# Gate matrices kept in DRAM by reading round instead of by token batch, in a hybrid decoder layer's dense expert stage

## The diff under test

The DRAM copy of the gates is laid out by reading round: for each of 16 rounds, 128 partitions by 1,984 numbers (15 batches of 128, then 64 for the samples). A round is read by one transfer of 128 rows of 7,936 bytes. Before, it was two transfers, one with 1,920 rows of 512 bytes and one with 128 rows of 256 bytes. A batch is now written as 2,048 rows of 512 bytes (before, 128 rows of 8,192 bytes), and the samples as 2,048 rows of 256 bytes (before, 128 rows of 4,096 bytes). The samples' gates are read into the end of the gate buffer, and their own buffer and DRAM tensor are gone.

```diff
-        gts, at = carve(at, 2, EG * TS)
...
-        gd = dram("gates", (NBATCH, P, D))
-        gd8 = dram("gates8", (P, P * TS))
+        GW = NBATCH * P + EG * TS
+        gd = dram("gates", (EN, P, GW))
...
             if k == 0:
-                dve.wait_ge(s_gt[r % 2], 32 * (r // 2 + 1))
+                dve.wait_ge(s_gt[r % 2], 16 * (r // 2 + 1))
...
-                dve.tensor_tensor(w, w, gts[:, r % 2, :].rearrange("p (j t) -> p j t", t=TS), ALU.mult).then_inc(s_w, 1)
+                dve.tensor_tensor(w, w, gate[r % 2][:, NBATCH * P:GW].rearrange("p (j t) -> p j t", t=TS), ALU.mult).then_inc(s_w, 1)
...
             if n < NBATCH and q % 4 == 3:
                 act.wait_ge(s_gev, q + 1)
-                act.dma_start(gd[n], gate[n % 2]).then_inc(s_gw[n % 2], 16)
+                act.dma_start(gd[:, :, n * P:(n + 1) * P].rearrange("r p c -> p r c"),
+                              gate[n % 2].rearrange("p (r c) -> p r c", c=P)).then_inc(s_gw[n % 2], 16)
             if q == NQ - 1:
                 act.wait_ge(s_gev, q + 1)
-                act.dma_start(gd8, gate[n % 2][:, 0:P * TS]).then_inc(s_gw[n % 2], 16)
+                act.dma_start(gd[:, :, NBATCH * P:GW].rearrange("r p c -> p r c"),
+                              gate[n % 2][:, 0:P * TS].rearrange("p (r c) -> p r c", c=EG * TS)).then_inc(s_gw[n % 2], 16)
...
-            sp.dma_start(gate[r % 2][:, 0:NBATCH * P].rearrange("p (b n) -> p b n", n=P),
-                         gd[:, :, r * P:(r + 1) * P].rearrange("b p n -> p b n")).then_inc(s_gt[r % 2], 16)
-            sp.dma_start(gts[:, r % 2, :], gd8[:, r * EG * TS:(r + 1) * EG * TS]).then_inc(s_gt[r % 2], 16)
+            sp.dma_start(gate[r % 2][:, 0:GW], gd[r]).then_inc(s_gt[r % 2], 16)
```

## What the kernel has to compute

```python
def peer(t, wq, keys, u_tab, v_tab):
    ...
        fs, fi = lax.top_k(cand.reshape(P_BLOCK, P_HEADS, P_TOPK * P_TOPK), P_TOPK)
        eid = jnp.take_along_axis(cid.reshape(...), fi, axis=-1)
        g = jax.nn.softmax(fs, axis=-1)
        act = jax.nn.gelu(jnp.einsum('td,thkd->thk', tb, u_tab[eid]).astype(F32), approximate=False)
        w = (g * act).astype(tb.dtype)
        return jnp.einsum('thk,thkd->td', w, v_tab[eid])
```

## Where the time went without the edit

| what | before |
|---|---|
| time, median of 3 (lowest to highest) | 3527.83 us (3520.11 to 3530.85) |
| span of the profiled execution (it has no separate time of its own) | 3524.7 us |
| PE / VectorE / GpSimd / ScalarE busy | 3247.4 / 2218.1 / 1024.3 / 542.5 us |
| PE busy in 2100 to 2500, 2500 to 3000, 3000 to 3520 us | 392.30, 497.68, 519.67 us |
| DMA share and granted clock, 1680 to 1900 us | 0.85 and 0.87 |
| chain that ended last | PE 68%, DVE 14%, DMA 9%, issue 3%, ACT 3%, SPq 2% |

### One profiled run, no edit

The page is one execution under the profiler, slowest core; times in us unless marked ns, Lnnn a source line. Parts: engine busy times, 40 slices in busy tenths (PEclk is TensorE's granted clock), DMA queues, the critical chain, the costliest instruction groups (busy, mean ns, idle before and its releaser), DMA issues.

```text
span 3524.7 us, 41022 instructions
## 1 busy us (share of the span) xinstructions
PE 3247.4 (92%) x15778; PEld 2804.6 (80%) x15778; DVE 2218.1 (63%) x3796; ACT 542.5 (15%) x1301; POOL 1024.3 (29%) x688
## 2 busy tenths in 40 slices
PE   8989889998998987669976999999999999999999
PEld 6866668877777766457866888999999989999998
DVE  2234654177885976689987985655556565655654
ACT  2221210202231310212665000000000000000000
POOL 0102210001331333421322242444444244444431
PEclk9999999999998999799987999999999999999999
DMA  4538774437895989775889899999999999999996
GB/s 180 195 102 313 277 289 155 160 137 275 349 406 210 399 351 413 285 301 195 341 311 331 305 384 412 388 391 403 394 401 388 382 407 406 390 396 392 388 386 260
DMA packets 226259, 1131.91 MB, mean 321 GB/s; under 512 B 25106, under 2 KB 68338, under 8 KB 115202
## 3 DMA queue, kind: packets, MB, share of 16 engines
q0 software_dynamic: 93776, 631.45, 45.6%
q1 hardware_dynamic: 129938, 481.57, 35.8%
q10 hardware_dynamic: 2352, 16.27, 1.2%
HBM read 1093.54 MB, written 35.64 MB: 320 GB/s over the span
## 4 chain that ended last, share of the span: by engine, by line
PE 68%; DVE 14%; DMA 9%; issue 3%; ACT 3%; SPq 2%; POOL 1%; POOLq 0%; DVEq 0%; ACTq 0%; another core or an unknown queue 0%
PE pj L2331 22%; PE pj L342 21%; PE pst L2298 19%; DVE wide L2246 3%; DMA gs<-in_peer_u,arena 3%; DVE gs L2234 2%; SPq L2463 1%; DMA ring<-in_w 1%; DMA out_ssm_s<-arena 1%; DMA ring<-in_up 1%; PE pj L1899 1%; DVE arena L2386 1%; ACT mix L2433 1%; POOL gs L2284 1%; DMA arena<-gates 1%
## 5 line engine op out<-in xcount | busy, mean ns | idle before, releaser
L2331 PE MATMUL pj<-arena,ring 128*128 128x248 f32 x4096 | 883.3, 375 | 29.9 <-DVE arena L2321 17.4
L2298 PE MATMUL pst<-hb,ring 128*128 128x248 f32 x4096 | 885.2, 375 | 14.2 <-DMA ring<-in_up 10.4
L2331 PEld LDWEIGHTS pj<-arena,ring 128*128 128x128 f32 x4096 | 783.7, 191 | 112.3 <-DVE arena L2321 17.8
L2298 PEld LDWEIGHTS pst<-hb,ring 128*128 128x128 f32 x4096 | 782.4, 192 | 95.2 <-DMA ring<-in_up 11.5
L2284 POOL DMA_INDIRECT gs<-in_peer_v,arena x272 | 481.7, 1771 | 877.2 <-DVE wide L2246 792.3
L2284 POOL DMA_INDIRECT gs<-in_peer_u,arena x272 | 461.4, 1696 | 872.5 <-DVE arena L2234 681.1
L2246 DVE SCALAR_TENSOR_TENSOR wide<-gs,arena,wide 128x2048 f32<-128x2048 f32 x271 | 636.7, 2349 | 71.5 <-DMA gs<-in_peer_v,arena 57.6
L2234 DVE CUSTOM_DVE_ANT_0 gs<-gs,wide 128x2048 f32<-128x2048 f32 x272 | 623.2, 2291 | 60.5 <-DMA gs<-in_peer_u,arena 43.7
L342 PE MATMUL pj<-hb,ring 128*128 128x256 f32 x2048 | 474.7, 386 | 4.4 <-DVE hb L276 3.2
L342 PEld LDWEIGHTS pj<-hb,ring 128*128 128x128 f32 x2048 | 390.2, 193 | 65.7 <-issue 10.6
L2340 DVE TENSOR_TENSOR xb<-pj,xb 128x248 f32<-128x248 f32 x256 | 104.6, 415 | 531.1 <-PE pj L2331 531.1
(11 more groups left out here) (394 smaller groups left out, 2116.3 us busy)
## 6 DMA issues: line engine op xcount, KB each, us to landing
ring<-in_w SPq DMA_DIRECT2D x160, 1024.0 KB, 6.7
ring<-in_up SPq DMA_DIRECT2D x128, 1024.0 KB, 9.0
ring<-in_down SPq DMA_DIRECT2D x256, 512.0 KB, 9.1
gates<-mix ACTq DMA_DIRECT2D x15, 1024.0 KB, 6.6
mix<-gates SPq DMA_DIRECT2D x16, 960.0 KB, 13.9
xb<-in_cache_k POOLq DMA_DIRECT2D x16, 512.0 KB, 6.3
wide<-in_cache_k POOLq DMA_DIRECT2D x16, 512.0 KB, 5.5
xb<-in_cache_v POOLq DMA_DIRECT2D x16, 512.0 KB, 10.4
```

The source lines that it names most:

```text
L2298: m = pe.matmul(pst[:, j % 2, 0:TD], ring[:, j % 2, c * P:(c + 1) * P], hb[:, c, XT:TA], start=(c == 0), stop=(c == DC - 1))
L2331: m = pe.matmul(sums(n), value_tile(n)[:, k * P:(k + 1) * P], wt[:, r % SLOTS * EG + k, :], start=(k == 0), stop=(k == EG - 1))
```

## On the chip

New time over old: 0.9973, so close to no change.

| what | before | after |
|---|---|---|
| time, median of 8 runs each on one chip (lowest to highest) | 3529.81 us (3520.11 to 3540.83) | 3516.66 us (3513.05 to 3523.90) |
| span of the profiled execution | 3524.7 us | 3522.2 us |
| start of the last block's transposes, by which the second half of the gate work opens | 1801.51 us | 1805.10 us |
| first down matmul | 1929.98 us | 1938.88 us |
| from those transposes to the first down matmul | 128.5 us | 133.8 us |

The ratio estimated from all the runs is 0.9973, with a 95% interval of 0.9960 to 0.9986: about 9.5 us less, clear of the noise but small. (The two medians alone differ by 13.2 us, within the interval's 5 to 14 us.) The profiled execution of after is its slowest. It reaches the transposes 3.6 us later than before's, in work that the change does not touch.

What follows compares the result with a forecast made beforehand. ScalarE and PE were taken to alternate on the gate quads, with PE alone setting the pace from about 2,060 us. The terms 20 + 12 - 11 - 8 gave 13 us slower: 3540 us, range 3508 to 3575 us.

Steps and rivals of the forecast that it cites:

- The read of round 0 turns from short to long rows: Start of the down stage: the 19.01 us read, as one megabyte in long rows, comes in about 8 us; 11 us gained.
- One transfer a round frees SyncE's queue: Down stage: without the second read holding SyncE's queue, PE's longest wait for an up load, 7.7 us, goes; 8 us gained.
- The remaining rounds, behind a busy PE, give nothing: Later rounds of gate reads in the down stage: they lie behind a busy PE, so no gain.
- The last two writes land about 12 us later: End of the gate stage: the last two writes come within 3 us of each other and land late; 12 us lost.
- Seven batches wait 3 us each for their stage buffer, by hold or by a full queue of ScalarE: Gate stage, 1811 to 1898 us: short writes take 13.9 us for 6.6, so stage buffers free late; 20 us lost.
- The strongest way to the other side: Gate writes: short ones land as fast as long, nothing held, both read gains stay: 3509 us; chance of faster 0.28.

Runs made afterwards that it cites:

- the second: The changed kernel run again with no edit, against the kernel before on one chip: 3518.28 us, ratio 0.9989 (0.9980 to 0.9999).

## Review

### Why the prediction was wrong

The main cause of the measured gain: before, 1,920 rows of 512 bytes went into SyncE's queue once a round, the small read behind them was held there for up to 18.2 us, and loads for the up projection (up loads) went out late. PE, which sets the pace, waited for them three times, 10.4 us in all, of which 7.7 us at once, and the 32 matmuls behind that wait took 1.6 us more, at a granted clock of 0.82. With long rows PE waits for none, and the down stage, from the first down matmul to the end, fell from 1594.7 to 1583.3 us. That it is the short rows ahead of the loads in the same queue was shown from both sides. With one short-row transfer a round and no second one, the up load was held 15.8 us and the down stage stayed at 1596.8 us. With the same short rows issued from ScalarE's queue it fell to 1582.6 us, and the time to 0.9977 of that of the kernel before (0.9956 to 0.9999). The Trainium skill's "DMA: Bandwidth & Descriptors", section "Queues, rings and completion order", says that each DMA engine takes the descriptors of one ring in order and takes turns between rings packet by packet. The two traces agree: behind short rows in its own queue an up load landed 28.7 us after its issue began, 15.8 us of them held at the issue; with the short rows in another queue every up load landed within 11.2 us.

Against this stands a gate stage (from the last block's transposes to the first down matmul) 5.3 us longer, so that about 6 us remain by the traces; the times say 9.5 us in the first series of runs and 3.9 us in the second.

Point by point, against the forecast of a slower kernel (3540 us, 13 us more):

- *The read of round 0 turns from short to long rows: 11 us gained.* The direction held. The read took 4.6 us; before, 19.0 us passed for the round's second, small read, held behind the 1,920 rows. That is 14.4 us gained.
- *One transfer a round frees SyncE's queue: 8 us gained.* The mechanism held, and is the main one; the term was undersized, as it took the longest wait for an up load (7.7 us) and not their sum (10.4 us). The stage gained 11.4 us. The words "one transfer a round" named the wrong half of it. With one transfer a round of short rows the kernel took 3529.2 us, no less than the kernel before. With two transfers a round but long rows it took 3516.7 us, as the changed kernel did.
- *The remaining rounds, behind a busy PE, give nothing.* Nearly: of the 10.4 us, PE waited 7.7 at about 2,180 us, 2.3 between 2,800 and 3,100 us and 0.3 after 3,300 us.
- *The last two writes land about 12 us later.* They did: 22.9 us against 7.1, so 15.8 us. The reason given was that two short writes come within 3 us of each other; the runs showed another, so that the size came out near is in part luck. It is the samples' write itself, of 2,048 rows of 256 bytes: with that one write long again, still 2.6 us behind a batch's short write, it landed in 8.8 us, and the kernel took 3509.9 us, 8.4 us less than the changed kernel on the same chip.
- *Seven batches wait 3 us each for their stage buffer, by hold or by a full queue of ScalarE: 20 us lost.* This is the step that failed. ScalarE waited 3.8 us in all (0.5 us in another trace of the same kernel), and its issues took 0.37 us each. The batches' writes landed in 8.0 us at the median, against 6.6 with long rows. The prediction had given them 13.9 us, the time of short reads in another stage. A batch takes about 11 us, so a write that lands in 8 us is done before its buffer is wanted. Those reads went the other way, among the up and down loads of their own queue, with the DMA engines busy for 0.94 to 1.00 of the time from 2,100 us on (0.85 while the gates are made); their time could not be carried over. Which of these differences makes the writes faster was not isolated. A queue with nothing else in it is not enough: the short reads issued from ScalarE's queue took 32.9 us at the median to land.

Put in with their measured sizes, the four terms give 3.8 + 15.8 - 14.4 - 10.4 = -5.2, or 5.2 us faster, where 20 + 12 - 11 - 8 had given 13 us slower. The one mis-sized term turned the sign. The strongest way to the other side, short writes that land like long ones, is what came for the batches and did not for the samples.

### What to carry to other kernels

A transfer of many short rows costs most as what stands ahead of others in its queue: before making its rows longer, see who is issued behind it, and whether another engine's queue is idle. Moved there, it must be issued early, as it took up to 65.2 us to land here. If a layout must put short rows on one side, put them where nobody waits for the landing: of the fifteen batch writes ScalarE waited for two, 3.8 us together, and the next batch's work hid the others, but the samples' write at the end, which SyncE waits for, landed 15.8 us later. Take the time of a transfer from rows of its own direction, queue and load.

### What the runs showed of the hardware

- An issue can hold its engine long: behind 1,920 rows of 512 bytes, SyncE's next issue took up to 18.2 us, whether that next transfer was a small read or a megabyte in long rows (15.8 us). The 1,920-row transfer itself was issued in 0.4 us at the median, but a second one straight behind the first took 6.6 and 11.9 us in two traces. Behind 2,048-row writes ScalarE's next issue, 4 us later, took 0.37 us. Why reads held the queue and writes did not was not tried; direction, spacing and load all differed.
- After a wait of 7.7 us PE's granted clock was 0.82 over 10 us, and 32 matmuls took 8.48 us; ahead of the wait it was 1.00, and 32 matmuls took 6.86 us.
- A megabyte written to DRAM in 512-byte rows landed in 8.0 us at the median, in 8,192-byte rows in 6.6 us; half a megabyte in 256-byte rows took 22.9 to 24.8 us in three traces, in 4,096-byte rows 7.1 to 10.7 us in four. The Trainium skill's "DMA: Bandwidth & Descriptors", section "Specifications", puts the least transfer for full rate at 512 bytes, with a read-modify-write below; the times agree with such a step, but no run here shows what happens inside.
